# Twenty-four instead of sixteen merge-gate tiles computed ahead, in an eight-core S5 and linear-attention backbone

**Profiler page.** The page is one execution under the profiler, slowest core; times in us unless marked ns, Lnnn a source line. Parts: engine busy times, 40 slices in busy tenths (PEclk is TensorE's granted clock), DMA queues, the critical chain, the costliest instruction groups (busy, mean ns, idle before and its releaser), DMA issues.

```text
span 1386.5 us, 21167 instructions; the slowest of 8 cores (1371.8 to 1386.5 us)
## 1 busy us (share of the span) xinstructions
PE 1079.4 (78%) x7552; PEld 596.2 (43%) x7648; DVE 949.3 (68%) x1446; ACT 652.5 (47%) x1130; POOL 120.0 (9%) x175
## 2 busy tenths in 40 slices
PE   0327789949778655899999688997988666999995
PEld 0216654424444432444444376444455443444442
DVE  5899699945336668889587554995557776245455
ACT  2355563644538654233226637365477673222232
POOL 2810000010120003000100100000000000000000
PEclk9868899979979655999999799998999768999997
DMA  9997729751991112356994974934102312269114
GB/s 169 197 138 162 164 86 148 95 101 33 105 143 32 36 56 38 69 83 95 198 173 122 171 194 108 137 49 119 20 10 45 62 43 54 31 138 189 16 72 171
DMA packets 181398, 141.09 MB, mean 102 GB/s; under 512 B 53744, under 2 KB 154672, under 8 KB 180272
## 3 DMA queue, kind: packets, MB, share of 16 engines
q1 hardware_dynamic: 94736, 98.74, 30.1%
q0 software_dynamic: 86560, 41.00, 26.3%
HBM read 136.96 MB, written 43.75 MB: 130 GB/s over the span
## 4 chain that ended last, share of the span: by engine, by line
PE 45%; DVE 28%; ACT 10%; DMA 8%; issue 7%; SPq 0%; another core or an unknown queue 0%; DVEq 0%; ACTq 0%; POOL 0%; POOLq 0%
PE ps L1951 9%; PE ps L2029 7%; PE ps L1953 6%; PE ps L1378 4%; PE ps L1515 3%; DMA mb<-w_mod 3%; DVE T L1300 2%; PE ps L1456 2%; DVE T L1302 2%; PE ps L1156 2%; PE ps L1522 2%; DMA wbf<-w_o 2%; DMA tb_gt<-GTp 1%; DVE E L1331 1%; PE ps L846 1%
## 5 line engine op out<-in xcount | busy, mean ns | idle before, releaser
L1951 PE MATMUL ps<-hT,wbf 128*128 128x512 bf16 x748 | 179.7, 379 | 8.6 <-DVE mg L1992 3.4
L1973 ACT ACTIVATE sg<-ps 128x512 f32<-128x512 f32 x96 | 57.3, 597 | 178.0 <-PE ps L1953 172.4
L2029 PE MATMUL ps<-mg,wbf 128*128 128x512 bf16 x502 | 114.7, 387 | 5.5 <-DMA wbf<-w_o 2.7
L1951 PEld LDWEIGHTS ps<-hT,wbf 128*128 128x128 bf16 x768 | 73.5, 98 | 96.6 <-issue 12.3
L1378 PE MATMUL ps<-hT,wbf 128*128 128x512 bf16 x500 | 110.6, 379 | 0.8 <-issue 0.3
L535 POOL DMA_DIRECT2D wbf<-w_in x42 | 37.1, 885 | 771.5 <-PE ps L1953 241.6
L1998 DVE TENSOR_TENSOR tAb<-sg,ps 128x512 f32<-128x512 f32 x64 | 43.9, 687 | 57.4 <-ACT sg L1973 56.6
L1209 PE MATMUL ps<-wbf,hT 128*128 128x256 bf16 x512 | 66.7, 295 | 20.7 <-DVE hT L864 11.0
L2029 PEld LDWEIGHTS ps<-mg,wbf 128*128 128x128 bf16 x512 | 50.8, 99 | 68.4 <-issue 10.4
L2067 DVE SCALAR_TENSOR_TENSOR xo<-ps,gate_l,xo 128x512 f32<-128x512 f32 x64 | 47.0, 747 | 42.0 <-PE ps L2029 41.8
L1378 PEld LDWEIGHTS ps<-hT,wbf 128*128 128x128 bf16 x512 | 49.6, 98 | 60.1 <-issue 1.0
(11 more groups left out here) (272 smaller groups left out, 2173.2 us busy)
## 6 DMA issues: line engine op xcount, KB each, us to landing
wbf<-w_in POOLq DMA_DIRECT2D x32, 512.0 KB, 13.3
xt<-x SPq DMA_DIRECT2D x4, 2048.0 KB, 44.8
tb_bt<-stg SPq DMA_DIRECT2D x32, 256.0 KB, 4.2
Bt<-tb_bt SPq DMA_DIRECT2D x8, 1024.0 KB, 10.4
GT<-tb_gt SPq DMA_DIRECT2D x16, 512.0 KB, 8.1
mb<-w_mod POOLq DMA_DIRECT2D x16, 512.0 KB, 13.2
xo<-x SPq DMA_DIRECT2D x4, 2048.0 KB, 20.1
xs_scr<-xo SPq DMA_DIRECT2D x4, 2048.0 KB, 13.2
```

The lines of the kernel that those rows point to most:

```text
L1951: pe.i.matmul(b1[:], wm[:, kt, oc2 * 128:(oc2 + 1) * 128], hTs(kt, tt * 512, 512), start=(kt == 0), stop=(kt == 7))
L1973: s_ma.inc(act.i.activation(SG[q % 2][:], PS[(q % 2) * 2][:], AF.Sigmoid), l, part, b, oc2, tt)
L2029: mm = pe.i.matmul(PS[q % 6][:], wv[oc // 2][:, kt, (oc % 2) * 128:(oc % 2 + 1) * 128], mg[:, kt * T + tt * 512: kt * T + (tt + 1) * 512], ...
```

**Starting point.**

| what | before |
|---|---|
| time, median of 3 | 1388.07 us (1386.92 to 1388.27) |
| profiled execution | 1387.54 us, span of its slowest core 1386.5 us |
| spans of the 8 cores | 1371.8 to 1386.5 us |
| PE busy | 1079.4 us (78%) |
| DVE busy | 949.3 us (68%) |
| ACT busy | 652.5 us (47%) |
| chain that ended last, by engine | PE 45%, DVE 28%, ACT 10%, DMA 8%, issue 7% |

**Reference program.**

```python
def trunk_layer(x, cond, p, s5_re0, s5_im0, gla0):
    mod = jax.nn.silu(cond) @ p['w_mod'] + p['b_mod']
    shift, scale, gate = jnp.split(mod[:, None, :], 3, axis=-1)
    h = rmsnorm(x, p['norm_g']) * (1.0 + scale) + shift
    proj = h @ p['w_in']
    u_a, gate_a, q, k, v, gate_b, g_low, m_a, m_b = jnp.split(proj, _split_points(), axis=-1)
    y_a, s5_re, s5_im = s5_branch(u_a, p, s5_re0, s5_im0)
    y_a = y_a * jax.nn.silu(gate_a)
    y_b, gla_s = gla_branch(q, k, v, g_low, p, gla0)
    y_b = y_b * jax.nn.silu(gate_b)
    merged = jax.nn.sigmoid(m_a) * (y_a @ p['w_pa']) + jax.nn.sigmoid(m_b) * (y_b @ p['w_pb'])
    x = x + gate * (merged @ p['w_o'])
    return x, s5_re, s5_im, gla_s
```

**Modification.**

`NM` is 24 instead of 16: in each layer the sigmoids of 24 `m_a` tiles are computed behind the gates, stored, and fetched in the merge, where only 8 tiles of branch a still compute theirs. The weight blocks `m0` 0 to 2 follow the gates' in the ring; `steps_at` (a function of `NM`) spreads the table steps differently. The state copies of ScalarE stand at other places among the tiles.

```diff
@@ -24,7 +24,7 @@
 RING = 7
 NROW = T // 64
 NP = NROW + 64
-NM = 16
+NM = 24
 MAGIC = 12582912.0
 TWO_PI = 2.0 * math.pi
 
@@ -1363,8 +1363,8 @@
             for i in at.get(32 + k, []):
                 state(i)
 
-    STATES_AT = [{31: [0], 33: [1], 34: [2], 36: [3], 37: [4], 39: [5], 40: [6], 42: [7], 43: [8], 45: [9], 46: [10], 47: list(range(11, 16))},
-                 {26: [0], 28: [1], 29: [2], 31: [3], 32: [4], 33: [5], 35: [6], 36: [7], 38: [8], 39: [9], 41: [10], 43: [11], 44: [12], 46: [13], 47: [14, 15]}]
+    STATES_AT = [{31: [0], 33: [1], 34: [2], 36: [3], 37: [4], 39: [5], 40: [6], 42: [7], 43: [8], 45: [9], 46: [10], 48: [11], 49: [12], 51: [13], 52: [14], 54: [15]},
+                 {26: [0], 28: [1], 29: [2], 31: [3], 32: [4], 33: [5], 35: [6], 36: [7], 38: [8], 39: [9], 41: [10], 43: [11], 44: [12], 46: [13], 48: [14], 49: [15]}]
 
     def pe_gates(l):
```

**Effect.** Run time went down by 0.7%.

| what | before | after |
|---|---|---|
| time, median | 1388.07 us | 1378.12 us |
| ratio, 95% interval | | 0.993 (0.9908 to 0.9952) |
| span of the slowest core, profiled | 1386.5 us (core 4) | 1379.8 us (core 2) |
| spans of the 8 cores | 1371.8 to 1386.5 us | 1359.8 to 1379.8 us |

A forecast was written before the change was run, and what follows sets the result against it. TensorE was to bound layer 1's merge, VectorE's tables and late xo loads most of layer 0's. About 0 behind layer 1's gates, -13.5 in its merge and +8 in layer 0 gave -5.5: 1382 us, range 1367 to 1391.

The forecast's parts named there:

- Behind the gates the moved tiles fill waiting time: Gates, both layers: eight moved tiles, 13.9 us, fill layer 0's 13.8 us of TensorE waiting but overrun layer 1's 9.1.
- the overrun: Behind layer 1's gates: eight moved tiles, 13.9 us, exceed the 9.1 us of waiting by 4.8 us.
- the sigmoid: Behind layer 1's gates: one more sigmoid adds 0.6 us beyond the waiting time.
- The kept clock gives 4 to 5 us back in layer 1: After the gates' wait in layer 1: the clock, 0.81 before, stays near full and returns 4 to 5 us.
- The merge of layer 1 loses 13.5 us: Merge of layer 1: TensorE, its bounding engine, has 13.9 us less to do, counted as -13.5 us.
- The merge of layer 0 gets 5 us longer: Merge of layer 0: later tables delay xo's loads, VectorE waits some 15 us, the end moves from 712 to about 717.
- 2 us for the clock after that pause: Layer 0, after TensorE's pause behind VectorE's wait for xo: the clock costs +2 us.
- the forecast for layer 1: Layer 1: about 0 behind the gates and -13.5 us in the merge.
- that for layer 0: Layer 0: +1 us at the gates, +5 in the merge, +2 for the clock, a loss of 8 us.

**Why the prediction was right, and where it missed.**

The forecast was 1382 us, down from 1388; measured were 1378.1 us (ratio 0.993, interval 0.9908 to 0.9952). The main cause is the merge of layer 1: eight tiles of it need four matmuls instead of twelve, TensorE bounds there, and the merge takes 130.3 us instead of 144.8 on the mean core. With the change in layer 1 alone the kernel took 1374.6 us (0.9919), a gain as large as that of the whole; with it in layer 0 alone 1383.5 us (0.9975).

- *Behind the gates the moved tiles fill waiting time.* Right. In layer 0 the wait for the state copies was 13.8 us and eight tiles are 13.9 us; the stretch grew by 0.9 us (1 forecast). In layer 1 the wait was 9.1 us, and it grew by 5.6 (4.8 for the overrun and 0.6 for the sigmoid forecast).
- *The kept clock gives 4 to 5 us back in layer 1.* Mis-sized: y (the S5 output) was 1.9 us shorter and the stretch behind it 0.3 longer. The granted clock did rise from 0.81 to 1.00 in the 25 us from 950 on, on core 4, but y also waits for its tables: on core 4 the wait for `GT` went from 0.5 to 1.6 us. This clock was counted for layer 1 alone; in layer 0 y was 2.6 us shorter too, and there the clock of the 8 us from 293 on went from 0.74 to 1.00 on core 4. The Trainium skill ("TensorE: Matmul & The Clock Gate", "What's actually happening") says that the gate has two levels, 1.2 and 2.4 GHz; by that rule a window's 0.74 is a mean of both. The trace agrees: the 8 us before it, when TensorE was idle, stood at 0.50, the lower level.
- *The merge of layer 1 loses 13.5 us.* Right: 14.5. TensorE was busy 125.6 us in it instead of 139.1 on core 4.
- *The merge of layer 0 gets 5 us longer, because the tables end later and the loads of the residual xo, which wait for them, come late.* Right in its mechanism; with the 2 us for the clock below it forecast 7 us, and 4.2 were measured. Part of the nearness is luck, as the sizes inside were off in both directions. On the mean core the three loads were issued 9 us later (6 forecast); VectorE came to the first position adds on xo, at tile 58, 8 us sooner (forecast: a merge 9 us shorter, but tile 58 sooner by 11 on the clock, which is not the same sum); the first load landed 12.5 us after its issue (14 to 18 forecast). VectorE waited 11.4 us, not 15. So the merge is 8.0 us shorter up to tile 58, 11.4 longer by the wait and 0.8 longer behind it.
- *What shows that cause.* With the table steps put back to their old tiles the loads went 13 us earlier, nothing waited at tile 58, and the merge took 165.8 us instead of 171.1. With the loads cut to an eighth, but as late, the merge took 158.8 us and the kernel 1365.5 us (0.9854); the same cut in the kernel before did nothing (0.9998). So the late loads cost about 12 us: the 8 that the moved tiles free in the merge of layer 0, and 4 more.
- *2 us for the clock after that pause.* Right, and it lies in the merge. After the wait the first eight matmuls of TensorE took 3.3 to 3.6 us on each of the eight cores, and 1.9 at that place before. On core 4 the first tile of twelve matmuls lost 2.0 us by this. The granted clock of core 2 was 0.52 in the 8 us after the pause. wo kept its time (76.8 us, 77.2 before).
- *What the prediction did not have*: the u stage of layer 1 was 3.6 us shorter in the profiled execution. It is 45.1 with the change in layer 0 alone and 49.1 with layer 1 alone. But it is 47.0 with the table steps put back and 48.7 with the twelve adds on other data, where layer 0 is changed too, and 45.2 in the kernel before with small loads, whose median time is that of before; within one kernel cores lie near 45 or near 51. So it is not shown to come from the change. In the trace VectorE waits there for the store of a table (14.4 us on core 4 before, 9.7 after). Why the store is slower on some cores was not settled. Nor did the prediction have the 2.6 us that the stretches without a row of their own became longer; 0.9 and 1.0 of them lie between the first score matmuls of gla and the merge, in layers 0 and 1, and their cause was not looked for.

By term, the forecast for layer 1 was some 3 us too good (the clock behind the gates) and that for layer 0 some 9 us too bad (its y, a wait for xo taken too long, the u stage, if that belongs to it), and 2.6 us elsewhere were missing; these errors cancel in part, and the sum was 4 us too high.

One expectation of the experiments fell: that taking the wait for xo out of the merge would free 10 us. With VectorE's twelve adds in the merge put on other data, the merge took 157.9 us but wo 82.4 instead of 76.8, and the kernel 1375.5 us (0.9915), 3 us less than after. The adds left in wo waited for the same loads (11.7 us on the mean core). Merge and wo together gave back 7.6 of the 12 us that the late loads cost.

**What to carry to other kernels.**

Work moved out of a stage shortened it where the relieved engine bounds the stage and where what is placed by counting tiles still came at the right time. Here table steps counted by tile slid six tiles back, and three loads of 2 MB slid with them, so the merge of layer 0 got 4.2 us longer, while the same change in layer 1, which builds no tables, gave 14.5 us in its merge. When tiles get faster, look for what is scheduled per tile, follow it to the transfer that it releases, and compare "issued" and "needed by" in the new timeline; the Trainium skill ("DMA: Bandwidth & Descriptors", "Rules for kernel authors") gives the same advice as issuing early and waiting late. The trace here has 15.25 us of waiting on core 2 where that was not kept, and the run with the loads cut to an eighth puts about 12 us on it.

**What was not expected of the hardware.**

The wait for the store of one 512 KB table in the u stage of layer 1 differed between cores of one execution, 9.8 us on core 6 and 14.4 on core 4, and the stage came out near 45 or near 51 us with it. With small loads of xo all cores were near 45, in the kernel before (44.8 to 46.0) as in the kernel after (44.8 to 45.4). But so they were with the change in layer 0 alone and full loads (44.8 to 45.3), so the traffic of xo is not shown to decide it. A single profile can therefore differ by 4 us in this stage without a difference in the median time.
